# Conditioning work moved out of the inversion and the walk, attention outputs by token block, and memory-cell roots by halves

## The chip, the cores and the metric

The kernel runs on one core of a Trainium2 chip. A core has a matrix engine (PE), a vector engine (DVE), a scalar engine (ACT), GpSimd (POOL) and a sync engine (SP) that here only issues transfers. Each engine executes its own instructions in the order in which the program wrote them, and engines wait for one another with semaphores. The metric is device time in microseconds, the median of several executions; lower is better.

## The reference, cut to what matters

Two small transformers run one behind the other on 256 tokens of width 1024, in float32. The shape of the computation is this (abridged):

```python
h  = rms_norm(x, norm_a)                              # layer 0: RWKV-7 time mixing
r, wdn, k, v, adn, gp = ((h + xx * mu[i]) @ w_in[:, ...] ...)
def step(S, inp):                                      # over 256 tokens, 16 heads of 64
    sa = einsum('bhvk,bhk->bhv', S, kk_t)
    S  = S * d_t - sa[..., None] * b_t + v_t[..., None] * k_t
    y  = einsum('bhvk,bhk->bhv', S, r_t)
x = x + (groupnorm(y) * gn_w + gn_b + bonus) * silu(gp) @ w_out_a
kv = rms_norm(x, norm_kv) @ w_kv                       # layer 1: attention, gated, at1
x = x + (softmax(q k^T / 8) v * silu(gate)) @ w_out_b
ada = silu(c) @ ada_w[l] + ada_b[l]                    # second model: six modulation vectors a layer
h = rmsnorm(x, norm_g[0]) * (1 + sc1) + sh1
y = (rmsnorm(mlstm(q2, k2, v2, gates), head_g) * sigmoid(og)) @ a_w_out
x = x + g1 * rmsnorm(y);  x = x + g2 * rmsnorm(relu(h2 @ w1)**2 @ w2)
# second layer: latent attention (q_a, kv_a, q_b, kv_b), at3, wo_d, and the second MLP
```

## The kernel before

**Split matmuls.** A float32 product is made of three matmuls on fp32r parts: high by high, high by low, low by high (lines L453 to L455, and L463 to L465 for products that are written transposed). A weight must therefore be cut in two first. All weights come in one stream of 95 panels of 2 MB (128 partitions by 4096 values), which SP loads one after the other into a ring of four slots (L1298). The load of panel i waits until panel i-4, which had the same slot, is released; since SP works in order, a load that waits holds up all loads behind it. A panel is cut in two units of 2048 values. For each, ACT copies the high part into a page (`split`, L1362), DVE subtracts and leaves the low part in the ring slot itself (L2024), and PE then multiplies with both. A slot is released when PE has done its last product with the panel.

**Conditioning panels.** 28 of the 95 panels, called ada, hold weights of the modulation vectors and are used once, with a single row. 22 of them go through DVE, in four quarters each (`ada(n)`, L1998; in the list of panels `ada_rows`). Six go through PE: `ada_direct` (L598) is eight matmuls with the weights moving, in 2 groups of 64 columns or 4 groups of 32, written to one bank; ACT copies the bank (L1455), `ada_turned` (L613) turns it with eight narrow matmuls (four in the program), and ACT copies the result (L1448).

**The order of the program.** In time: projections of the RWKV layer; the inversion of the 64x64 triangular blocks, six levels (L763); the chunk walk (products S, y and U, with the state, L818 to L905); the output product wo_a; k1, q1, v1, g1; the attention at1; its output product wo_b; the transposed normed input hT_c and, from it, q2, k2, gates, v2 and og of the memory cell; the eight heads; wo_c; the first MLP (up and down panels by turns); the latent attention q_a, kv_a, q_b, kv_b with at3; wo_d; the second MLP. `split_tok` and `split_blocks` are two ways to run a product: the first takes a column half with both token blocks, the second takes token block 0 over all columns and then token block 1. With the second, work for the next stage on token block 0 can be put between the quarters of token block 1: `turn_block` (L535) writes the transpose of one token block, `transposes` (L560) of all.

**Before hT_c.** After wo_b, DVE adds the product to the residual X (`add_to_x`, L1984), ACT squares the sum (L1389) and takes the root (L1391, whose table is loaded by `warm_root`, L1395), DVE refines the root and scales (L1966), and PE transposes. ACT's instructions for the high parts of later panels (L1362) stand in the same queue. In the first model's walk SP holds ada panel 5 back until the inversion's product X, level 5, is finished (L1296).

## Time and profile before

| what | value |
|---|---|
| median of 3 runs | 1044.55 us (1044.28 to 1046.2) |
| the profiled execution | 1044.3 us |
| its span | 1042.4 us |
| PE busy | 992.4 us, 95% of the span |
| DVE busy | 745.6 us, 72% |
| ACT busy | 525.8 us, 50% |
| weights through the ring | 95 loads of 2 MB, mean DMA rate 197 GB/s |

PE is busy nearly all the time, so the table says where the time is bound but not which wait could go. The waits that are left lie at the joints between stages; they are read from timelines of single stretches, engine by engine. A timeline row gives the start, the length, the engine, the line, the operation with tiles and shape, how many instructions the row groups, and in brackets the idle time ahead of it with the engine and line that ended it. "issue" means that the profile shows nothing that was waited for.

### The profile page before, as it was taken

The page shows a single profiled execution, that of the slowest core. Times are in us where ns is not written, and L with a number is a line of the kernel's source. Part 1 is how long each engine was busy: PE and PEld are TensorE (multiplying, and loading weights), DVE is VectorE, ACT ScalarE, POOL GpSimd, SP SyncE. Part 2 cuts the span into 40 slices and gives each one's busy share as a digit, 9 for nine tenths or more (in the row PEclk, how much of TensorE's full clock was granted, in tenths as well). Part 3 has the DMA queues.
Part 4 walks back from the last instruction along what each step waited for, and adds up shares of the span by engine and source line. Part 5 has one row for each costly group of instructions (what it writes and reads, how often), then busy time and mean ns, then how long its engine had stood idle before and what let it go on. Part 6 is the DMA issues. An engine that isn't in the chain of part 4 may idle for free.

```text
span 1042.4 us, 19320 instructions
## 1 busy us (share of the span) xinstructions
PE 992.4 (95%) x8274; PEld 865.1 (83%) x8274; DVE 745.6 (72%) x1245; ACT 525.8 (50%) x798; POOL 36.5 (4%) x33
## 2 busy tenths in 40 slices
PE   5999999978999999999989999999999899999996
PEld 4788899977788888788857899999698788999995
DVE  6789889577889958636589666666587895664444
ACT  2358431316454677455366545454365855445441
POOL 0000044200000100000000000000000000000000
PEclk9999899989999999999999999999999999999999
DMA  9664410393455560564264477777646444576511
GB/s 382 246 284 161 162 43 4 129 401 123 160 214 217 217 243 12 232 243 162 81 242 162 168 288 301 292 283 273 232 182 226 178 162 162 177 299 251 173 71 41
DMA packets 15221, 205.33 MB, mean 197 GB/s; under 512 B 1816, under 2 KB 1816, under 8 KB 2976
## 3 DMA queue, kind: packets, MB, share of 16 engines
q1 hardware_dynamic: 14544, 202.48, 51.2%
q10 hardware_dynamic: 592, 1.61, 0.5%
q8 instruction: 66, 1.08, 0.4%
q14 instruction: 19, 0.16, 0.0%
HBM read 203.03 MB, written 1.05 MB: 196 GB/s over the span
## 4 chain that ended last, share of the span: by engine, by line
PE 85%; DVE 9%; ACT 2%; issue 2%; DMA 1%; SPq 0%; DVEq 0%; ACTq 0%
PE bank L453 20%; PE bank L454 20%; PE bank L455 20%; PE bank L763 5%; PE bank L402 4%; DVE slot_parts L2024 2%; PE bank L666 1%; PE bank L560 1%; PE bank L905 1%; PE bank L744 1%; PE bank L639 1%; DMA pc<-in_params 1%; PE bank L628 1%; PE bank L535 1%; ACT arena L1440 1%
## 5 line engine op out<-in xcount | busy, mean ns | idle before, releaser
L453 PE MATMUL bank<-page_parts 128*128 128x512 f32 (+3 forms) x1222 | 429.0, 351 | 8.1 <-DVE page_parts L2306 2.1
L2024 DVE TENSOR_TENSOR slot_parts<-ring,page_parts 128x2048 fp32r<-128x2048 f32 (+2 forms) x117 | 261.5, 2251 | 59.5 <-ACT page_parts L1362 58.8
L455 PE MATMUL bank<-page_parts 128*128 128x512 f32 (+2 forms) x750 | 291.2, 388 | 0.0
L454 PE MATMUL bank<-slot_parts,page_parts 128*128 128x512 f32 (+2 forms) x750 | 291.1, 388 | 0.0
L453 PEld LDWEIGHTS bank<-page_parts 128*128 128x128 f32 x1222 | 232.2, 190 | 38.6 <-issue 3.6
L1362 ACT ACTIVATE page_parts<-ring 128x2048 fp32r<-128x2048 f32 (+2 forms) x121 | 224.8, 1883 | 60.5 <-PE bank L455 29.5
L455 PEld LDWEIGHTS bank<-page_parts 128*128 128x128 f32 x750 | 141.5, 189 | 29.0
L454 PEld LDWEIGHTS bank<-slot_parts,page_parts 128*128 128x128 f32 x750 | 141.7, 189 | 26.6
L1440 ACT ACTIVATE arena<-bank 128x512 f32<-128x512 f32 (+2 forms) x134 | 74.2, 575 | 126.8 <-PE bank L455 66.9
L454 PE MATMUL bank<-page_parts 128*128 128x256 f32 x472 | 133.6, 283 | 0.0
L455 PE MATMUL bank<-page_parts,slot_parts 128*128 128x256 f32 x472 | 133.6, 283 | 0.0
L1998 DVE CUSTOM_DVE_ANT_0 ring<-ring,small 128x1024 f32<-128x1024 f32 x88 | 104.1, 1229 | 0.0
L454 PEld LDWEIGHTS bank<-page_parts 128*128 128x128 f32 x472 | 90.6, 192 | 0.5
L455 PEld LDWEIGHTS bank<-page_parts,slot_parts 128*128 128x128 f32 x472 | 90.6, 192 | 0.0
L2575 DVE TENSOR_TENSOR page_parts<-arena,page_parts 128x512 fp32r<-128x512 f32 x24 | 16.6, 693 | 80.6 <-ACT page_parts L1778 80.6
L1774 ACT ACTIVATE arena<-bank 128x512 f32<-128x512 f32 x24 | 14.3, 598 | 112.2 <-PE bank L455 112.2
L763 PE MATMUL bank<-arena 64*64 64x64 f32 x1792 | 53.0, 218 | 2.0 <-issue 2.0
L763 PEld LDWEIGHTS bank<-arena 64*64 64x64 f32 x1792 | 52.7, 135 | 2.1 <-issue 2.1
L402 PE MATMUL bank<-arena,ring 128*128 128x256 f32 x192 | 41.9, 380 | 0.0
L402 PEld LDWEIGHTS bank<-arena,ring 128*128 128x128 f32 x192 | 36.4, 190 | 5.2 <-DMA ring<-in_stream 0.3
L2254 DVE TENSOR_TENSOR arena<-arena,bank 128x512 f32<-128x512 f32 x36 | 24.1, 684 | 16.7 <-PE bank L763 16.4
L560 PE MATMUL bank<-cc,arena 128*128 128x128 f32 x142 | 19.3, 291 | 16.4 <-DVE arena L1966 13.3
(317 smaller groups left out, 1108.1 us busy)
## 6 DMA issues: line engine op xcount, KB each, us to landing
ring<-in_stream SPq DMA_DIRECT2D x95, 2048.0 KB, 8.3
arena<-in_x SPq DMA_DIRECT2D x2, 512.0 KB, 4.2
arena<-in_gn ACTq DMA_DIRECT2D x2, 512.0 KB, 4.4
out<-arena SPq DMA_DIRECT2D x2, 512.0 KB, 2.6
cc<-in_consts SPq DMA_DIRECT2D x1, 835.5 KB, 6.5
small<-in_cond ACTq DMA_DIRECT2D x1, 512.0 KB, 11.0
pc<-in_params SPq DMA_DIRECT2D x1, 287.0 KB, 6.8
arena<-in_head_sel ACTq DMA_DIRECT2D x1, 32.0 KB
```

What stands on the lines that cost most here:

```text
L402: ins = mm(b[:, half * T:(half + 1) * T], weights[:, k, ct * P:(ct + 1) * P], src[:, k, :], start=(k == 0), stop=(k == k_tiles - 1))
L453: mm(out, a[0], b[0], start=start, stop=False)
L454: mm(out, a[0], b[1], start=False, stop=False)
L455: return mm(out, a[1], b[0], start=False, stop=stop)
L560: ins = nc.tensor.transpose(b[:, jj * T + tb * P:jj * T + (tb + 1) * P], src[:, tb, j * P:(j + 1) * P], ident)
L763: ins = mm(b[q * LC:(q + 1) * LC, j * LC:(j + 1) * LC], lhs(q, j), rhs(q, j), start=True, stop=True)
L1362: act(unit_parts(n)[0], unit_values(n)[1], ACT.Copy).then_inc(ac.step("w_hi"), 1)
L1440: act(dst, bank(product)[:, 0:n].rearrange("p (a b) -> p a b", a=dst.shape[1]) if len(dst.shape) == 3 else bank(product)[:, 0:n], kw.get(" ...
L1998: V.tensor_tensor_reduce(W, W, cond_row, 1.0, 0.0, ALU.mult, ALU.add, accum_out=ADA[:, at:at + 1]).then_inc(dv.step("ada_done" if ct == 3 ...
L2024: tt(unit_parts(n)[1], lo, hi, ALU.subtract).then_inc(dv.step("w_lo"), 1)
L2254: tt(dst[:, g], dst[:, g], bank((name, l, g))[:, :].rearrange("p (j t) -> p j t", j=8), ALU.subtract).then_inc(dv.frees((name, l, g)), 1)
L2575: tt(AF_LO[:, n % 2, 2 * i:2 * i + 2, :], a, hi, ALU.subtract).then_inc(dv.step("relu2"), 1)
```

## The change

**Inversion and walk.** DVE's ada quarters inside the inversion's first levels are gone, and four are made behind level 4; the walk has four instead of twelve; PE's conditioning panel between walk and wo_a is gone. SP no longer holds ada panel 5, but wo_a's second panel, until the walk's product S of chunk 2 is finished. Fewer panels lie between g1 and wo_a.

**wo_b and v2.** wo_b runs by token block; the transposes of hT_c's token block 0 stand between the halves of its token block 1. v2 comes first in the memory cell, also by token block, with hT_c's second token block between; then gates, spread, q2, k2, og. A conditioning panel is multiplied at at1's end, ahead of o1T, and turned within wo_b. Its ring slot lies between wo_b's two panels.

**at3 and wo_d.** Likewise a conditioning panel at at3's end, ahead of o3T, turned within wo_d; the modulation is computed behind the first low parts of the second MLP.

**Memory cell's end.** Inverse roots are taken by halves of the heads, the first while heads still run; scaling by the root and by the gate is one operation for each head and token block; the low and high parts of wo_c are cut earlier; the second conditioning panel uses four groups.

**First MLP.** One more ada panel is worked in. The number of panels, 95, and how many go through DVE and PE do not change; their order in the ring does.

```diff
--- before.py
+++ after.py
@@ -753,7 +768,7 @@
             grams(1)
             turn("at", lambda j: AR[:, j, 0, :])
             project_rows("g", G_PAGES, 1)
-            ada(6)
+            ada(4)
             turn("bt", lambda j: bhat[:, j, :])
             def tiles64(product, lhs, rhs):
...
             rotation["at"] = 2
-            ada_direct(groups=4)
             turn_block("yT", Yr, 0, lambda g: (sem("y_gated"), g + 1))
             stage[0] = "attention"
             def beside_wo_a(tb, n):
...
-                elif (tb, n) == (1, 0):
+                if (tb, n) == (1, 0):
                     turn_block("yT", Yr, 1, lambda g: (sem("y_gated"), 2 + g + 1))
                 elif (tb, n) == (1, 2):
                     turn_block("hT_b", XN, 0, lambda g: (sem("xn"), 3))
...
+            stage[0], reserved = "wo_b", []
+            loaded = block_panels("wo_b", from_first(15, 16, 3, 10), lambda: reserved.append(direct_panel()))
             attention("at1", NH, HD, scores1, V1)
+            ada_direct(reserved[0], groups=4)
             transposes("o1T", O1, ready=lambda i: (sem("o1"), 1 + i // 3))
-            stage[0] = "wo_b"
-            for half in range(2):
-                split_tok(("wo_b", half), split_parts(O1_PAGES), first_of(15, 16, 3), wait=("o1T_split", 0) if half == 0 else None)
+
+            def beside_wo_b(tb, n):
+
+                if (tb, n) == (0, 2):
+                    ada_turned()
+                elif (tb, n) == (1, 2):
+                    turn_block("hT_c", XN, 0, lambda g: (sem("xn"), 5))
+
+            def beside_v2(tb, n):
+
+                if (tb, n) == (0, 2):
+                    turn_block("hT_c", XN, 1, lambda g: (sem("xn"), 6))
+
+            split_blocks("wo_b", split_parts(O1_PAGES), from_first(15, 16, 3, 10), lambda tb, k: (sem("o1T_split"), k // 2 + 1), beside_wo_b,
+                         loaded=loaded)
             def spread(i):
...
@@ -1104,49 +1128,41 @@
             rotation["banks"] = list(range(8))
-            ada_direct()
-            pe.wait_ge(sem("xn"), 6)
-            transposes("hT_c", XN)
-            ada_turned()
             stage[0] = "mlstm"
-            for name in ("q2", "k2"):
-                split_T((name,), split_parts(MLSTM_PAGES), first_of(6, 14, 11), wait=("hT_c_split", 0) if name == "q2" else None)
-                if name == "q2":
-                    ada(1)
...
@@ -1180,7 +1196,7 @@
                     mm(b[:, 129:258], w[:, T:T + P], V2[:, 1, g, :], start=False, stop=True).then_inc(filled(("num", g)), 1)
             rotation["banks"] = kept
             ada_direct()
-            ada_direct()
+            ada_direct(groups=4)
             transposes("h2T", H2, ready=lambda i: (sem("h2"), 1 + i // 2))
             ada_turned()
             mlp(0, "wo_c", split_parts(H2_PAGES), "h2T_split", lambda tb, n: ada_turned() if (tb, n) == (0, 2) else None)
@@ -1279,8 +1295,9 @@
             pe.wait_ge(sem("zeros"), 6)
             attention("at3", MH, DV, scores3, V3)
+            ada_direct(groups=4)
             transposes("o3T", O3, ready=lambda i: evacuated(("at3", "O", i)))
-            mlp(1, "wo_d", split_parts(O3_PAGES), "o3T_split", lambda tb, n: None)
+            mlp(1, "wo_d", split_parts(O3_PAGES), "o3T_split", lambda tb, n: ada_turned() if (tb, n) == (0, 2) else None)
         @block.sync
@@ -1293,8 +1310,8 @@
                 if i >= SLOTS:
                     sp.wait_ge(*order[i - SLOTS][1])
-                if name == ("ada_rows", 5):
-                    sp.wait_ge(*finished(("X", 5, 3)))
+                if name == ("wo_a", 1):
+                    sp.wait_ge(*finished(("S", 2)))
                 sp.dma_start(ring[:, i % SLOTS, :], stream[i]).then_inc(sem(f"slot_loaded{i % SLOTS}"), 16)
             for tb in range(TB):
                 sp.wait_ge(sem("final"), tb + 1)
...
-            page_used.update({6: finished(("o1T", 3)), 14: finished(("at1", "O", 3)), 11: finished(("wo_b", 1, 1))})
-            split(unit_of["q2", 0] + 1)
+            page_used.update({6: finished(("o1T", 3)), 14: finished(("at1", "O", 3)), 1: finished(("at1", "O", 3)), 2: (sem("o1"), 2),
+                              11: finished(("wo_b", 1, 1))})
+            split(unit_of["v2", 1] + 1)
             warm_root()
-            x_squares("wo_b")
-            ada_direct()
-            mod_scaled("hT_c", 0, hT2)
-            ada_turned()
-            for i in range(2):
-                split(ahead(("q2", i)))
-                pair([d[:, 2 * i:2 * i + 2, :] for d in Q2T_OF], ("q2", i))
-            for i in range(2):
-                copy(K2T[:, 2 * i:2 * i + 2, :], ("k2", i))
+            for tb in range(TB):
+                x_block("wo_b", tb)
+                p, (scale, bias) = ("hT_c", tb, 0), MODS[0]
+                act_.wait_ge(sem("mod"), 1)
+                act_.wait_ge(*finished(p))
+                for j in range(4):
+                    act(hT2[:, j, tb * P:(tb + 1) * P], bank(p)[:, j * P:(j + 1) * P], ACT.Identity, scale=scale[:, j:j + 1],
+                        bias=bias[:, j:j + 1]).then_inc(ac.frees(p) if j == 3 else ac.step(), 1)
+            for tb in range(TB):
+                for half in range(2):
+                    copy(V2[:, tb, 4 * half:4 * half + 4, 0:DV], ("v2", half, tb))
+            page_used.update({13: finished(("hT_c", 1, 1)), 8: finished("gates")})
             gb = par("gate_b")
             act_.wait_ge(*finished("gates"))
             act(i_row[0:8, :], bank("gates")[0:8, 0:T], ACT.Identity, bias=gb[0:8]).then_inc(ac.step(), 1)
...
@@ -1834,22 +1853,24 @@
                 if h == 4:
                     for tb in range(TB):
                         copy(G1[:, tb, 0:512], ("og", 0, tb))
+                if h == 5:
+                    split(unit_of["wo_c", 0])
+                if h == 7:
+                    act_.wait_ge(*ac.last)
+                    act(G1[:, :, 0:512], G1[:, :, 0:512], ACT.Sigmoid).then_inc(ac.step("og_half"), 1)
                 if h >= 2:
                     h_squares(h - 2)
-                if h == 6:
-                    split(unit_of["wo_c", 0])
-            act_.wait_ge(*ac.last)
-            act(G1[:, :, 0:512], G1[:, :, 0:512], ACT.Sigmoid).then_inc(ac.step("og_half"), 1)
-            h_squares(MH - 2)
             for tb in range(TB):
                 copy(G1[:, tb, 512:1024], ("og", 1, tb), func=ACT.Sigmoid)
+            h_squares(MH - 2)
             h_squares(MH - 1)
             page_used.update({p: finished(("num", MH - 1)) for p in (3, 4, 12, 14)})
-            split(unit_of["wo_c", 0] + AHEAD)
+            split(unit_of["wo_c", 0] + 1)
             ada_direct()
             scaled("h2T", H2T, par("head_g"))
             page_used[2] = (sem("h2"), 2)
+            split(unit_of["wo_c", 1])
             ada_turned()
             ada_direct()
             split(unit_of["wo_c", 1] + 1)
...
             split(unit_of["wo_d", 0] + AHEAD)
+            ada_direct()
             plain("o3T", O3T)
             split(unit_of["wo_d", 1] + 1)
+            ada_turned()
             warm_root()
             mlp(1, "wo_d")
...
@@ -2253,9 +2280,9 @@
                         dve.wait_ge(*finished((name, l, g)))
                         tt(dst[:, g], dst[:, g], bank((name, l, g))[:, :].rearrange("p (j t) -> p j t", j=8),
                                       ALU.subtract).then_inc(dv.frees((name, l, g)), 1)
-                    if l < 3 and g % 2:
-                        ada(1)
                 beside(l)
+                if l == 4:
+                    ada(4)
             def pairs_of(a, hp):
                 return a.rearrange("p (j h v) -> p j h v", j=8, h=2)[:, :, hp, :]
...
-                    ada(6)
+                    ada(4 * c)
                 if c == 2:
                     split(unit_of["wo_a", 0])
                 p = ("S", c)
...
@@ -2583,16 +2610,17 @@
                     split(unit_of["cq"] + 1)
-            norm()
-            ada(2)
-            split_h("hT_c", MLSTM_PAGES)
-            for n in range(4):
-                next_unit(("q2", 0))
-                if n == 0:
-                    ada(2)
-                elif n == 1:
-                    modulation(4, 6, ())
-                    gate_column(0)
+            modulation(4, 6, ())
+            gate_column(0)
+            u = unit_of["v2", 0]
+            for tb in range(TB):
+                add_to_x("wo_b", (tb,))
+                split(u + 2 * tb)
+                norm_block(tb)
+                split(u + 2 * tb + 1)
+                split_rows("hT_c", MLSTM_PAGES, 0, tb)
+            split(unit_of["q2",] + 1)
+            ada(4)
             dve.wait_ge(sem("gate_ln"), 1)
             stt(f_row[0:8, :], f_row[0:8, :], 0.0, t_row[0:8, :], ALU.min, ALU.subtract).then_inc(dv.step(), 1)
...
@@ -2659,19 +2696,17 @@
                     dve.wait_ge(*dv.last)
                     if g >= 1:
                         finish_head(g - 1)
-                if h == 7:
+                if h == 5:
                     split(unit_of["wo_c", 0])
+                elif h == 6:
+                    head_roots(0)
             finish_head(MH - 1)
             dve.wait_ge(sem("og_half"), 1)
-            gate_half(0)
+            gated_heads(0)
+            head_roots(1)
             dve.wait_ge(*evacuated(("og", 1, 1)))
-            gate_half(1)
-            dve.wait_ge(*dv.last)
-            rsqrt(stat[:, 0, :], stat[:, 0, :], 1.0 / DV, EPS)
-            for half in range(2):
-                h = H2[:, :, half * 512:(half + 1) * 512].rearrange("p b (h d) -> p b h d", d=DV)
-                tt(h, h, h_sq[:, :, 4 * half:4 * half + 4].unsqueeze(3).to_broadcast([P, TB, 4, DV]), ALU.mult).then_inc(dv.step("h2"), 1)
-            split_h("h2T", H2_PAGES)
+            gated_heads(1)
+            split_h("h2T", H2_PAGES, between=lambda: split(unit_of["wo_c", 0] + 1))
             split(unit_of["wo_c", 1] + 1)
             modulation(6, 10, (1,))
             mlp(0, "wo_c")
```

The three places below are where the order of instructions moved. On SP, ahead of the walk, each row is a load, and in brackets what it waits for (`ada_done`: DVE has used up a conditioning panel; `bank_full`N: PE has filled bank N again, here as the release of the slot, and in the first row before, the inversion's X as well). Before:

```order
L1298 DMA ring<-in_stream 128x4096 [waits bank_full7]
L1298 DMA ring<-in_stream 128x4096 [waits bank_full5,bank_full1]
L1298 DMA ring<-in_stream 128x4096 [waits ada_done] x6
L1298 DMA ring<-in_stream 128x4096 [waits bank_full2]
L1298 DMA ring<-in_stream 128x4096 [waits bank_full0]
L1298 DMA ring<-in_stream 128x4096 [waits bank_full1]
L1298 DMA ring<-in_stream 128x4096 [waits bank_full2]
L1298 DMA ring<-in_stream 128x4096 [waits bank_full3]
```

After:

```order
L1315 DMA ring<-in_stream 128x4096 [waits bank_full1]
L1315 DMA ring<-in_stream 128x4096 [waits ada_done]
L1315 DMA ring<-in_stream 128x4096 [waits bank_full6,ada_done]
L1315 DMA ring<-in_stream 128x4096 [waits ada_done] x2
L1315 DMA ring<-in_stream 128x4096 [waits bank_full6]
L1315 DMA ring<-in_stream 128x4096 [waits bank_full7]
L1315 DMA ring<-in_stream 128x4096 [waits bank_full0]
L1315 DMA ring<-in_stream 128x4096 [waits bank_full1]
```

Before, the load that waits for the inversion has six behind it that wait for nothing but DVE's use of conditioning panels; now two loads, ada panel 5 and wo_a's first, go ahead of the held one (`bank_full6`, the walk's S).

On ACT at the end of wo_b, `slot_loaded`N is the arrival of a panel in ring slot N; `w_hi` copies go from ring to page, the squares go from arena to arena (L1389 before, L1695 after, where token blocks are squared one by one), and L1455 copies a conditioning row. Before:

```order
L1362 ACTIVATE page_parts<-ring 128x2048 [waits bank_full3,slot_loaded2]
L1362 ACTIVATE page_parts<-ring 128x2048 [waits bank_full6,slot_loaded2]
L1395 ACT_TABLE_LOAD
L1395 ACTIVATE small<-cc 128x1
L1389 ACTIVATE arena,small<-arena 128x1024 [waits bank_free6,bank_free4]
L1389 ACTIVATE arena,small<-arena 128x1024 [waits bank_free7,bank_free5]
L1391 ACTIVATE small<-small,cc 128x2 [waits x_sq]
L1455 ACTIVATE cc<-bank 128x512 [waits bank_full0]
```

After:

```order
L1379 ACTIVATE page_parts<-ring 128x2048 [waits bank_full2,slot_loaded3]
L1379 ACTIVATE page_parts<-ring 128x2048 [waits bank_full6,slot_loaded3]
L1379 ACTIVATE page_parts<-ring 128x2048 [waits bank_full6,slot_loaded0]
L1379 ACTIVATE page_parts<-ring 128x2048 [waits o1,slot_loaded0]
L1412 ACT_TABLE_LOAD
L1412 ACTIVATE small<-cc 128x1
L1695 ACTIVATE arena,small<-arena 128x1024 [waits bank_free4,bank_free3]
L1697 ACTIVATE small<-small,cc 128x1 [waits x_sq]
L1813 ACTIVATE arena<-bank,ADA,MOD 128x128 [waits bank_full0,mod]
L1813 ACTIVATE arena<-bank,ADA,MOD 128x128 x3
```

Four copies, the last two of a panel in slot 0, stand before the table load and the square of token block 0; before there were two, of a panel in slot 2.

On PE, the same place. `xn` is DVE's scaled X, `o1T_split` the parts of the attention's output. Before, the rows that follow wo_b:

```order
L598 MATMUL bank<-ring,small 64x512 [waits slot_loaded1,bank_free0]
L598 MATMUL bank<-ring,small 64x512 x7
L560 MATMUL bank<-cc,arena 128x128 [waits bank_free1,xn]
L560 MATMUL bank<-cc,arena 128x128 x3
L560 MATMUL bank<-cc,arena 128x128 [waits bank_free2]
```

After, from the end of wo_b's first column half of token block 1:

```order
L456 MATMUL bank<-page_parts 128x512
L454 MATMUL bank<-page_parts 128x512 [waits o1T_split]
L455 MATMUL bank<-slot_parts,page_parts 128x512
L456 MATMUL bank<-page_parts 128x512
L550 MATMUL bank<-cc,arena 128x128 [waits xn,bank_free0]
L550 MATMUL bank<-cc,arena 128x128 x3
L550 MATMUL bank<-cc,arena 128x128 [waits xn,bank_free1]
L550 MATMUL bank<-cc,arena 128x128 x3
L454 MATMUL bank<-page_parts 128x512
```

The transposes now stand inside wo_b: the second half of token block 1 (L454 at the end) is queued behind the wait for `xn`.

## Rows read from the trace of the kernel before

**Rows 1.** Page, part 1: busy us (share of the span) and instructions of each engine.

```profile
PE 992.4 (95%) x8274; PEld 865.1 (83%) x8274; DVE 745.6 (72%) x1245; ACT 525.8 (50%) x798; POOL 36.5 (4%) x33
```

**Rows 2.** Windows of PE: start:end, length, busy (matmuls), granted clock, DMA share, GB/s.

```profile
146.00:198.00 52.00, 52.00 (x1777) 1.00 0.07 22
208.00:210.00 2.00, 2.00 (x78) 1.00 1.05 451
214.00:216.00 2.00, 2.00 (x45) 0.50 1.03 442
224.00:230.00 6.00, 5.53 (x110) 0.50 0.98 371
236.00:240.00 4.00, 2.53 (x48) 0.63 0.30 123
404.00:418.00 14.00, 14.00 (x62) 1.00 0.17 47
```

**Rows 3.** Timeline of PE in the walk: start, length, operation, [idle before and releaser].

```profile
206.68 1.73 PE L763 MATMUL bank<-arena 64*64 64x64 f32 x52 [2.00 <-issue]
...
212.63 0.79 PE L832 MATMUL bank<-arena 64*64 64x64 f32 x18 [2.13 <-issue]
...
224.47 1.23 PE L843 MATMUL bank<-arena 64*64 64x64 f32 x19 [2.32 <-issue]
...
237.47 1.65 PE L861 MATMUL bank<-arena,cc 64*64 64x64 f32 x25 [1.98 <-issue]
```

**Rows 4.** Page, parts 3, 5 and 6: fetch queue, costliest groups, weight loads.

```profile
q8 instruction: 66, 1.08, 0.4%
...
L453 PE MATMUL bank<-page_parts 128*128 128x512 f32 (+3 forms) x1222 | 429.0, 351 | 8.1 <-DVE page_parts L2306 2.1
...
ring<-in_stream SPq DMA_DIRECT2D x95, 2048.0 KB, 8.3
```

**Rows 5.** Timeline of PE: transposes after an idle, then the stretch before q2.

```profile
11.68 3.65 PE L560 MATMUL bank<-cc,arena 128*128 128x128 f32 x16 [11.68 <-DVE arena L1966]
...
430.48 1.97 PE L560 MATMUL bank<-cc,arena 128*128 128x128 f32 x16 [1.01 <-DVE arena L1966]
...
432.28 0.95 PE L613 MATMUL bank<-cc 128*128 128x1 f32 x8
...
433.93 0.35 PE L463 MATMUL bank<-page_parts 128*128 128x256 f32 x1 [0.69 <-DVE page_parts L2071]
```

**Rows 6.** Timeline of ACT at the end of wo_b.

```profile
411.49 3.71 ACT L1362 ACTIVATE page_parts<-ring 128x2048 fp32r<-128x2048 f32 x2
...
415.21 1.28 ACT L1395 ACT_TABLE_LOAD   x1
...
423.99 1.06 ACT L1389 ACTIVATE arena<-arena 128x1024 f32<-128x1024 f32 x1 [7.28 <-DVE arena L1984]
```

**Rows 7.** Timeline of DVE at at1's end and before hT_c.

```profile
401.18 0.69 DVE L2405 TENSOR_TENSOR arena<-bank,small 128x512 f32<-128x512 f32 x1
...
429.01 1.42 DVE L1966 TENSOR_SCALAR arena<-arena,small 128x1024 f32<-128x1024 f32 x2
```

**Rows 8.** Timeline of PE after the memory cell.

```profile
524.01 7.09 PE L598 MATMUL bank<-ring,small 128*64 128x512 f32 x32
...
531.90 2.20 PE L560 MATMUL bank<-cc,arena 128*128 128x128 f32 x16 [0.80 <-DVE arena L2673]
...
540.03 0.50 PE L453 MATMUL bank<-page_parts 128*128 128x512 f32 x1 [1.31 <-DVE slot_parts L2024]
```

**Rows 9.** Timeline of ACT, then of PE, at the first MLP's end.

```profile
731.83 2.87 ACT L1362 ACTIVATE page_parts<-ring 128x1536 fp32r<-128x1536 f32 x2 [2.69 <-DMA ring<-in_stream]
...
744.71 0.60 ACT L1425 ACTIVATE arena<-bank 128x512 f32<-128x512 f32 x1 [4.07 <-PE bank L455]
...
754.01 1.97 PE L560 MATMUL bank<-cc,arena 128*128 128x128 f32 x16 [0.64 <-DVE arena L1966]
```

**Rows 10.** Timeline of DVE at at3's end.

```profile
825.13 0.69 DVE L2405 TENSOR_TENSOR arena<-bank,small 128x512 f32<-128x512 f32 x1
```

145 lines of the change are left out of this document (81 added, 64 removed).

## The prediction

> **What bounds the kernel now.** I read the page first: PE is busy 992.4 of 1042.4 us [rows 1], so only about 50 us of it is waiting, plus whatever PE does at half clock. Then I read PE's timeline stage by stage for its gaps, and for each gap on a joint the timelines of the engine that ended it. The reader is to see three things. First, in the inversion PE has no gap: 1777 matmuls, busy all 52 us, clock 1.00, with DMA nearly idle [rows 2]. Second, in the walk, with DMA saturated, PE stops four times for about 2 us each with "issue" as the cause [rows 3], and the granted clock falls to 0.50, 1.2 of 2.4 GHz, for parts of it [rows 2]. Third, the joints (attention end to wo_b, wo_b to q2, heads to wo_c, MLP to latent attention) each cost under 2 us of gap [rows 5, 8, 9]; they are tuned so that every load lands, is cut by ACT and then DVE, and is ready in time. So what the change does to the order of loads and of ACT's queue matters more than the work it moves.
>
> **Inversion and walk, a gain.** The profile's fetch queue brought 66 packets, 1.08 MB, 16 KB each [rows 4]. PE has 8274 matmuls and as many weight loads [rows 1], 16,548 instructions; divided by 66 that is 251 a packet, so PE's instructions come by this queue. I read the four gaps of 2.00, 2.13, 2.32 and 1.98 us [rows 3], 8.4 us together, as PE waiting for a packet behind ring traffic: they are about a packet of instructions apart, and where DMA is at 0.07 there is none [rows 2]. After a gap the clock falls. At full clock 2 us held 78 matmuls, at 0.50 the same 2 us held 45: 0.85 us lost. In 224 to 230, 110 matmuls took 5.53 us busy; at 39 a microsecond they need 2.8, so 2.7 lost. In 236 to 240, 48 took 2.53, 1.3 lost [rows 2]. That is 4.85 us, about 5.4 with the edges of the slow stretches. The change lets no load run there: up to 8.4 + 5.4 = 13.8 us. But two ring loads and the group-norm rows, about 5 MB, now run at the start of the inversion, some 13 us. Matmuls there run at 1777/52 = 34 a microsecond, so a packet (about 125 matmuls with their weight loads) lasts 3.7 us and three fetches fall into the stretch. Bounds: no stall, or three of 2.1 us and one slow-clock stretch of 1.5, 7.8 us. I take two and one slow stretch, 5.7, since three out of about four such fetches stalled in the walk, but some of this traffic is not at full rate. Net **+8.1 us**, bounds +3 (part of the walk's gaps stays) and +13.8. DVE's removed quarters in the inversion give nothing: PE is never idle there. PE's removed 2.7 us ahead of wo_a also give nothing: wo_a waits for DVE's low parts of y (L2306) [rows 4], and DVE's work there is unchanged; if that cover were gone it would be worth those 2.7.
>
> A rule speaks against this term. In the trace PE waits in the walk only. The Trainium skill, page "Runtime: NRT & Kernel Launch", section "Instruction fetch mechanics", says that the sequencer fetches the next 16 KiB block while it executes the current one, so that crossing a boundary is mostly hidden. By it the walk's gaps are not fetches and loads neither cost nor give here. The trace agrees in the inversion and not under load [rows 2, 3]. It is one of the rivals.
>
> **at1's end to the memory cell, the decisive loss.** Before, attention's last gather ends at 401.87 [rows 7], and q2 starts at 433.93 [rows 5]. After, step by step:
> Conditioning on PE uses the bank that waits for that gather; half of a two-group panel's 7.09/2 = 3.55 [rows 8] is 1.8: to 403.8. The o1T transposes, 1.97 [rows 5]: 405.8. With ACT's copy and DVE's first part, wo_b starts near 406.3. Token block 0 is 48 matmuls at 0.226 us (62 in 14 us [rows 2]), 10.8, plus the turned conditioning 0.95 [rows 5]: 418.1. Two quarters of token block 1, 5.4: T = 423.5. Here PE's next instruction waits for `xn` of token block 0.
> That wait is long. ACT's queue holds four copies of v2's panels before the square that `xn` needs. The last two are of v2's second panel, which goes to slot 0, wo_b's first panel's slot. That slot is released by PE's last product with that panel, which is token block 1's: at T. So the load starts when PE stops. After T: 8.3 us for the load [rows 4]; two copies 3.71; table load and warm root 1.5; square 1.06 plus 0.2 for its read-out [rows 6]; root 0.3 and DVE's refinement 0.8 (both estimates, from such small operations at about 0.2 each); one token block of scaling, 0.7 (two are 1.42 [rows 7]). Sum 16.6: PE resumes at 440.1. After 11.68 us without work, 16 transposes took 3.65 us, against 1.97 when PE had been busy [rows 5]; so after this idle I add 1.7 for the slow clock. Then transposes 1.0 and the other two quarters 5.4: v2 starts at 448.2 to 449. I take 449: **-15.1 us** against 433.93. What is queued behind: the second half of wo_b on PE, token block 1's addition and square, and every later load. Bounds: -13 (copies faster because the load ahead is long there) and -18 (load slowed by the next one beside it).
>
> **Memory cell.** hT_c's second token block is now within v2: another 1.0 us of transposes [rows 5], and the cuts of og delay the heads by about 0.2: **-1.3**, bounds 0 and -2. At the end of the heads, the second conditioning panel at four groups saves 1.8 on PE, and earlier cuts of wo_c can take away part of the gaps of 0.80 and 1.31 [rows 8]; the roots by halves keep DVE as the last to end. Bounds 0 and 1.8 + 0.80 + 1.31 = 3.9; I take the middle, **+2.1**.
>
> **First MLP and latent attention.** The ring's order shifts by one. At the MLP's start, two panels wait for a release one panel later and land late by what 8.3 us of load and a copy of 1.9 (half of 3.71) leave uncovered: between 0 and about 2 each, taken **-2.3** in all. At its end q_a now waits for the down panel before the last, not for the last up panel. The last down panel's 48 matmuls (10.8 us) end just behind ACT's square at 744.71 [rows 9], so that release is about 734.4; q_a lands at 742.7 instead of just before 731.83 [rows 9]. ACT's two copies of it, 2.87, and DVE's two low parts, 3.4, stand before the four squares and the norm: copies end at 745.6, low parts at 747.6 to 748, and the norm's last multiply, due then, is behind two more; I make it **-3.7** at the transposes of 754.01 [rows 9]. Bounds 0 (the conditioning on PE covers) and -5.
>
> **at3 and wo_d.** at3's own cuts of wo_d are late by part of a load: **-0.6**, bounds 0 and -1.6. At its end conditioning, 1.8, waits as above for the last gather at 825.82 [rows 10], and o3T after it, less what the transposes had to wait anyway: -1.5. On PE the turned conditioning costs 0.95, and ACT's copy of it holds the table load and the cuts, 1.6 more, before the second MLP's first token-block transposes: **-4.05** together, bounds -2 and -5.
>
> **Sum.** 8.1 - 15.1 - 1.3 + 2.1 - 2.3 - 3.7 - 0.6 - 4.05 = -16.85. Against the profiled execution's 1044.3 us that is 1061.2; the median of the runs is 1044.55, so the profile is 0.25 under it. I predict **1061 us**.
>
> **Rivals.** (1) *The wait inside wo_b isn't there*: if v2's second panel's slot is free early enough, by 418.1 less the 16.6 us' share of load and copies, near 406, then `xn` is ready at T, and the block order pays: v2 would start near 423.5 + 1.0 + 5.4 = 430. Then this term is +3.9 and the sum is +2.2: **1042 us**, faster. For it: every other joint is timed so. Against it: the slot's last reader is the very matmul behind which PE waits. (2) *The losses behind the memory cell are covered* by PE's conditioning and DVE's slack: without -2.3 - 3.7 - 0.6 - 4.05 the time is **1050.5**. (3) *Loads don't matter for PE's issue* in walk or inversion, or the inversion pays as much as the walk gains: the first term is 0 to +1 and the time **1068.5**. That is also the time by the rule of the Trainium skill named above. (4) *The change does not free the walk*: nothing loads there by SP's new hold, so I give this no chance of its own.
>
> **Chances and range.** Forecast 0.55; (2) 0.15; (3) 0.18; (1) 0.12, of which a third ends within 0.2% of before (about what a measurement of this kernel can tell from no change). The bounds of the large terms (walk +13.8, wait -13) reach 1052 on the fast side and those of the other side about 1069. The range is 1048 to 1069: it takes in (2) and most of (3), and leaves out (1). Faster by over 0.2%: 0.08; within 0.2%: 0.05; slower by over 0.2%: 0.87.
>
> **What would show it.** Right: a single PE gap of 13 to 18 us inside wo_b, ended by DVE's scaling, with the square's idle ended by a copy whose own idle was ended by a ring load; no "issue" gap of 2 us in the walk, some near the inversion's start; transposes of hT_d and of the second MLP late by 3 to 4 us against the stage's start. Wrong: a short gap in wo_b, which makes rival (1); 2 us gaps left in the walk without loads; a gap ahead of wo_a that takes up the walk's gain.

## The result

The changed kernel takes 1066.18 us in the median (1064.46 to 1067.22, four runs); the kernel before took 1044.47 beside it. The ratio is 1.0199 with a 95% interval of 1.0181 to 1.0217. The forecast was 1061 us, slower, with a range of 1048 to 1069. By the time alone the result is nearer to the third rival's 1068.5 than to the forecast; what decides between them is the stages below. The later runs were made on other chips, where the kernel before took 1045.1 to 1046.1, so below a run is told by its ratio to the kernel before that ran beside it; 0.001 is about 1 us. A gain over the changed kernel is the difference of two such ratios, known to 2 to 3.5 us either way, so where it is that small the reading rests on the stretch of the trace that the edit touches.

PE's busy time did not move (992.8 us for 992.4 [rows 1]); the loss is all in its idle time (71.8 us for 50.0). The page of the changed kernel, its parts 1 and 4 (the chain that ended last, shares of the span by engine):

```profile
PE 992.8 (93%) x8274; PEld 863.9 (81%) x8274; DVE 748.9 (70%) x1282; ACT 524.5 (49%) x799; POOL 34.8 (3%) x33
...
PE 78%; DVE 9%; DMA 5%; ACT 4%; issue 2%; SPq 0%; DVEq 0%; ACTq 0%
```

The chain now has 5% on DMA, 1% before. PE's windows (columns as in [rows 2]) show the inversion's start, its rest, the walk, the end of wo_b, what followed it, and the memory cell's end:

```profile
146.00:166.00 20.00, 16.95 (x495) 0.91 0.66 258
166.00:198.00 32.00, 32.00 (x1106) 1.00 0.02 5
205.00:225.00 20.00, 19.30 (x665) 1.00 0.02 5
414.00:434.00 20.00, 3.27 (x16) 0.63 0.53 210
433.00:436.00 3.00, 2.89 (x11) 0.50 0.00 0
541.00:550.00 9.00, 6.50 (x28) 0.62 0.74 316
```

The walk, 205 to 225, now has DMA at 0.02 and a clock of 1.00 where [rows 2] had DMA near 1.0 and a clock down to 0.50; the inversion's start is the place with traffic, and PE is busy there 17 of 20 us. In 414 to 434 PE did 3.3 us of work, and the granted clock behind it was 0.50 (1.2 of 2.4 GHz).

PE's timeline of the changed kernel at the joints:

```profile
155.26 5.53 PE L778 MATMUL bank<-arena 64*64 64x64 f32 x127 [1.94 <-issue]
...
161.89 6.22 PE L778 MATMUL bank<-arena 64*64 64x64 f32 x205 [1.10 <-issue]
...
245.27 0.77 PE L454 MATMUL bank<-page_parts 128*128 128x512 f32 x1 [1.28 <-DVE page_parts L2333]
...
398.88 0.47 PE L454 MATMUL bank<-page_parts 128*128 128x512 f32 x1 [0.66 <-DVE page_parts L2098]
...
433.11 1.94 PE L550 MATMUL bank<-cc,arena 128*128 128x128 f32 x8 [16.73 <-DVE arena L2002]
...
441.05 0.39 PE L454 MATMUL bank<-page_parts 128*128 128x512 f32 x1
...
540.86 1.06 PE L575 MATMUL bank<-cc,arena 128*128 128x128 f32 x8 [1.92 <-DVE arena L2659]
...
545.54 0.76 PE L454 MATMUL bank<-page_parts 128*128 128x512 f32 x1 [2.50 <-issue]
...
568.59 1.06 PE L550 MATMUL bank<-cc,arena 128*128 128x128 f32 x8 [1.17 <-DVE arena L2002]
...
610.26 0.35 PE L454 MATMUL bank<-page_parts 128*128 128x256 f32 x1 [1.25 <-DVE slot_parts L2049]
...
770.51 2.14 PE L575 MATMUL bank<-cc,arena 128*128 128x128 f32 x16
...
840.24 0.52 PE L643 MATMUL bank<-cc,arena 128*128 128x128 f32 x3 [0.74 <-ACT arena L1680]
...
870.11 1.06 PE L550 MATMUL bank<-cc,arena 128*128 128x128 f32 x8 [1.46 <-DVE arena L2002]
```

Two of the same places in the kernel before, wo_a's first product and the first MLP's first transposes:

```profile
252.98 0.47 PE L453 MATMUL bank<-page_parts 128*128 128x512 f32 x1 [1.07 <-DVE page_parts L2306]
...
558.75 1.06 PE L535 MATMUL bank<-cc,arena 128*128 128x128 f32 x8 [1.17 <-DVE arena L1977]
```

The rows of [rows 3] with 2 us of "issue" are gone from the walk (the longest left is 0.34); two, of 1.94 and 1.10, stand at the start of the inversion. The largest wait of the program is the one of 16.73 us inside wo_b, ended by DVE's scaling. ACT's timeline there:

```profile
424.81 3.71 ACT L1379 ACTIVATE page_parts<-ring 128x2048 fp32r<-128x2048 f32 x2 [15.06 <-DMA ring<-in_stream]
...
428.54 1.28 ACT L1412 ACT_TABLE_LOAD   x1
...
429.94 1.04 ACT L1695 ACTIVATE arena<-arena 128x1024 f32<-128x1024 f32 x1
```

ACT stood idle 15.06 us until a ring load landed, copied two units of v2's second panel in 3.71, loaded the table, and only then squared token block 0.

With the same work met at the same place of both traces, the loss of each stage is a difference of differences. Times are PE's starts in us:

| stage, and the work at its end | before | after | gained or lost | forecast |
|---|---|---|---|---|
| to wo_a's first product | 252.98 | 245.27 | +7.7 | +8.1 |
| to the memory cell's first product (q2, now v2) | 433.93 | 441.05 | -14.8 | -15.1 |
| to the end of the heads (conditioning on PE) | 524.01 | 532.41 | -1.3 | -1.3 |
| to the first MLP's first transposes | 558.75 | 568.59 | -1.4 | +2.1 |
| to its third up panel | 597.99 | 610.26 | -2.4 | -2.3 |
| to the transposes for the latent attention | 754.01 | 770.51 | -4.2 | -3.7 |
| to at3's last head | 822.21 | 840.24 | -1.5 | -0.6 |
| to the second MLP's first transposes | 847.90 | 870.11 | -4.2 | -4.05 |
| span | 1042.4 | 1064.6 | 0 | 0 |

### The profile page after: what moved, and what is told of

The parts are those of the page before. It is cut to its first block, busy times and chain, and to the rows that moved or that the text cites. A ratio compares the mean times of both kernels' runs of the same rounds, so it can differ in the third digit from the quotient of the medians.

```text
span 1064.6 us, 19367 instructions
## 1 busy us (share of the span) xinstructions
PE 992.8 (93%) x8274; PEld 863.9 (81%) x8274; DVE 748.9 (70%) x1282; ACT 524.5 (49%) x799; POOL 34.8 (3%) x33
## 4 chain that ended last, share of the span: by engine, by line
PE 78%; DVE 9%; DMA 5%; ACT 4%; issue 2%; SPq 0%; DVEq 0%; ACTq 0%
PE bank L454 19%; PE bank L456 19%; PE bank L455 19%; PE bank L778 5%; DMA ring<-in_stream 5%; PE bank L403 4%; DVE slot_parts L2049 2%; PE bank L681 1%; ACT page_parts L1379 1%; PE bank L575 1%; PE bank L550 1%; PE bank L759 1%; PE bank L613 1%; DMA pc<-in_params 1%; PE bank L654 1%
## 5 line engine op out<-in xcount | busy, mean ns | idle before, releaser
L454 PE MATMUL bank<-page_parts 128*128 128x512 f32 (+2 forms) x1238 | 435.2, 351 | 10.5 <-issue 2.5
L456 PE MATMUL bank<-page_parts 128*128 128x512 f32 (+2 forms) x750 | 292.2, 390 | 0.0
L454 PEld LDWEIGHTS bank<-page_parts 128*128 128x128 f32 x1238 | 236.0, 191 | 41.0 <-issue 9.3
L456 PEld LDWEIGHTS bank<-page_parts 128*128 128x128 f32 x750 | 142.1, 189 | 29.3
L455 PE MATMUL bank<-page_parts 128*128 128x256 f32 x488 | 138.1, 283 | 0.0
L456 PE MATMUL bank<-page_parts,slot_parts 128*128 128x256 f32 x488 | 138.1, 283 | 0.0
L455 PEld LDWEIGHTS bank<-page_parts 128*128 128x128 f32 x488 | 93.6, 192 | 0.5
L456 PEld LDWEIGHTS bank<-page_parts,slot_parts 128*128 128x128 f32 x488 | 93.6, 192 | 0.0
L2602 DVE TENSOR_TENSOR page_parts<-arena,page_parts 128x512 fp32r<-128x512 f32 x24 | 16.6, 692 | 69.7 <-ACT page_parts L1790 69.7
L1333 POOL TENSOR_TENSOR arena<-arena,cc 128x512 f32<-128x512 f32 x20 | 27.1, 1377 | 168.4 <-DVE arena L2241 136.6
```

What stands on the lines that cost most here:

```text
L454: mm(out, a[0], b[0], start=start, stop=False)
L455: mm(out, a[0], b[1], start=False, stop=False)
L456: return mm(out, a[1], b[0], start=False, stop=stop)
L1333: nc.gpsimd.tensor_tensor(CT[:, g], PB[:, g // 2, g % 2, :, 0, :], level[:, l:l + 1, :].to_broadcast([P, 8, LC]), ALU.mult).then_inc(sem(" ...
L2602: tt(AF_LO[:, n % 2, 2 * i:2 * i + 2, :], a, hi, ALU.subtract).then_inc(dv.step("relu2"), 1)
```

## The experiments

All take the changed kernel and alter one thing, unless said otherwise.

**The copies of v2's second panel behind the squares.** The theory was that the order of ACT's queue, not the panel or the block order, makes the wait in wo_b.

```diff
-            split(unit_of["v2", 1] + 1)
+            split(unit_of["v2", 0] + 1)
             warm_root()
             for tb in range(TB):
                 x_block("wo_b", tb)
+                if tb == 1:
+                    split(unit_of["v2", 1] + 1)
...
                 add_to_x("wo_b", (tb,))
-                split(u + 2 * tb)
+                if tb == 0:
+                    split(u)
                 norm_block(tb)
```

> The changed kernel, with ACT's two copies of v2's second panel behind the squares of both token blocks, and DVE's low parts of it behind the norm of token block 1. My theory: PE's wait of 16.73 us inside wo_b is the load of that panel, which starts only when PE stops, standing in ACT's queue ahead of the square. Then the wait falls under 1 us, the slow clock behind it goes too, and the time is 1066.2 - 17 = 1048 to 1050 us. Rival: the panel itself is late wherever it is copied, since its slot is released inside wo_b; then the wait moves to v2's second half, where PE arrives about 12 us after the release while load, copy and low part take 8.4 + 1.9 + 2.25 = 12.5 us alone and up to 17 us with a second load beside it: 4 to 6 us stay and the time is 1053 to 1055 us. Second rival: the chain of addition, square and norm needs the time anyway: 4 us stay inside wo_b, also 1053 us.

Measured: 1.0021 (1.0010 to 1.0031), so 1.8%, some 18.6 us, came back, a little more than the theory gave. ACT's square, then PE's transposes and PE's first product with v2's second panel in this run:

```profile
410.58 1.06 ACT L1695 ACTIVATE arena<-arena 128x1024 f32<-128x1024 f32 x1 [0.50 <-DVE arena L2011]
...
415.05 1.03 PE L550 MATMUL bank<-cc,arena 128*128 128x128 f32 x8
...
428.02 0.50 PE L454 MATMUL bank<-page_parts 128*128 128x512 f32 x1 [0.16 <-DVE slot_parts L2051]
```

ACT's idle ahead of the square is 0.50 us, ended by DVE's addition; the transposes start with no wait, and PE's wait for the late panel is 0.16 us. Both rivals fall: the panel's load and cut were hidden by 13 us of PE's work (415.05 to 428.02) as soon as nothing urgent stood behind its copies. The rest of the change is then 0.1 to 0.3% slower than the kernel before.

**Loads back in the walk.** The question is what made the walk faster: loads that no longer run there, or conditioning that DVE and PE no longer do.

```diff
                 if name == ("wo_a", 1):
-                    sp.wait_ge(*finished(("S", 2)))
+                    sp.wait_ge(*finished(("X", 5, 3)))
```

> The changed kernel, in which SP holds wo_a's second panel only until the inversion's last product (X, level 5), no longer until the walk's S of chunk 2: three weight loads (wo_a's second, k1's two) then run during the walk, and nothing else changes; DVE's and PE's conditioning work stays out of the walk. My theory: the walk's gain comes from loads not running beside PE's instruction fetches. Then gaps of about 2 us with no named releaser come back in the walk, three or so in some 18 us, and slow clock after them: 5 to 9 us lost, 1071 to 1075 us. Rival: the gain comes from the conditioning quarters that DVE no longer does in the walk and from PE's conditioning panel behind it; then nothing is lost and the time is 1066 us. By the rule in the Trainium skill's page Runtime: NRT & Kernel Launch, section Instruction fetch mechanics, that crossing a block boundary is mostly hidden, it is also 1066 us.

Measured: 1.0265 (1.0236 to 1.0293), about 7 us slower than the change. The walk's window, and PE's timeline in the walk and at wo_a's first product:

```profile
205.00:225.00 20.00, 15.06 (x444) 0.87 0.57 213
```

```profile
212.96 1.73 PE L778 MATMUL bank<-arena 64*64 64x64 f32 x52 [1.44 <-issue]
...
220.29 1.22 PE L847 MATMUL bank<-arena 64*64 64x64 f32 x18 [3.50 <-issue]
...
243.08 1.79 PE L920 MATMUL bank<-arena 64*64 64x64 f32 x54 [1.02 <-issue]
...
253.28 0.47 PE L454 MATMUL bank<-page_parts 128*128 128x512 f32 x1 [1.28 <-DVE page_parts L2333]
```

The loads bring DMA to 0.57 in this window, and PE three gaps of 1.44, 3.50 and 1.02 us without a releaser and a clock of 0.87. wo_a starts at 253.28, 8.0 us later than in the changed kernel, though no conditioning is back; 1.35 of that lies ahead of the walk, where the inversion starts later and its second gap is longer in this trace (1.91 us for 1.10). From the first row of L789 (L804 after the change), ahead of the walk, to the walk's last product (L905; L920) it takes 48.45 us before, with 7 loads' bytes in it, 35.54 in the changed kernel with 0.6, and 42.37 here with 3.0: three loads take back 6.8 of the 12.9 us. No run brings back the other four. But the waits for DVE in the walk are as short before (one of 0.78) as after (0.78 and 0.29), and from the walk's last product to wo_a it is 6.0 us before and 5.7 after, so the conditioning that DVE and PE no longer do there can have given about 0.3 us.

What PE waits for in those gaps the profile's rows don't name, but the trace holds the start and length of each packet of the fetch queue of [rows 4]. In the undisturbed inversion of the kernel before, packets of 16 KB start every 3.4 to 4.1 us; in its walk the four gaps of [rows 3] fall at packets that start 5.8 to 7.5 us behind the one before, and PE resumes 1.4 to 1.6 us behind the end of each. The two gaps at the inversion's start of the changed kernel and the three above end in the same way, 1.3 to 1.5 us behind a packet's end. The packets themselves take no longer than in the inversion (0.9 to 1.1 us for 0.9 to 1.4); they start late. So PE waits for instructions there. The rule of the Trainium skill ("Runtime: NRT & Kernel Launch", "Instruction fetch mechanics"), that block crossings are mostly hidden, holds in the changed kernel's trace where DMA is idle (32 us of the inversion without a gap) and not where ring loads run (gaps of 1.02 to 3.50 us above).

**One load less at the inversion's start.**

```diff
-                if name == ("wo_a", 1):
+                if name == ("wo_a", 0):
                     sp.wait_ge(*finished(("S", 2)))
```

> The changed kernel, in which SP holds wo_a's first panel, not its second, until the walk's S of chunk 2: one load less at the start of the inversion. My theory: the two gaps at the inversion's start (1.94 and 1.10 us) and the slow clock between them are fetches beside loads; with 2 MB less there one gap and part of the slow clock go, 1.5 to 3 us earlier at the walk's end; but behind the walk four loads instead of three must land before k1, and wo_a's first product waits for a load of 8.4 us, two copies and low parts from S on, so that 0 to 3 us of it are lost again: 1063.5 to 1067 us. Rival: the start of the inversion is slow for another reason (the products g before it); then its gaps stay and only the loss behind the walk is seen: 1068 us or more.

Measured: 1.0276 (1.0247 to 1.0304), 8 us slower than the changed kernel, beyond what the theory gave and in the rival's range, but without the rival's sign: of the gaps at the inversion's start one is gone. PE's window at the inversion's start, PE's two waits, and ACT's copy of wo_a's first unit:

```profile
146.00:166.00 20.00, 17.88 (x558) 1.00 0.46 161
```

```profile
156.35 6.16 PE L778 MATMUL bank<-arena 64*64 64x64 f32 x195 [2.12 <-issue]
...
226.32 1.08 PE L858 MATMUL bank<-arena 64*64 64x64 f32 x29 [0.78 <-DVE arena L2344]
...
244.32 1.65 PE L858 MATMUL bank<-arena 64*64 64x64 f32 x26 [11.25 <-DVE arena L2344]
...
239.43 1.91 ACT L1379 ACTIVATE page_parts<-ring 128x2048 fp32r<-128x2048 f32 x1 [10.85 <-DMA ring<-in_stream]
```

The first half was right: one gap instead of two, clock 1.00 instead of 0.91, and the walk's product of L858 at 226.32 instead of 229.68 in the changed kernel. The second half I had missed: wo_a's first copy and low part stand in ACT's and DVE's queues within the walk, and with the load late they hold DVE's scaling of the state for 11.25 us. It is the same fault as at wo_b, made anew.

**The conditioning row first at the memory cell's end.** In the changed kernel wo_c's first product waits 2.50 us with no releaser named. It needs the bank that held the second conditioning row. ACT's rows there:

```profile
542.97 1.93 ACT L1379 ACTIVATE page_parts<-ring 128x2048 fp32r<-128x2048 f32 x1
...
544.82 0.62 ACT L1472 ACTIVATE cc<-bank 128x512 f32<-128x512 f32 x1
```

The row's copy ends at 545.44, behind a copy for wo_c that the change put ahead of it; PE starts at 545.54.

```diff
-            split(unit_of["wo_c", 1])
             ada_turned()
             ada_direct()
+            split(unit_of["wo_c", 1])
             split(unit_of["wo_c", 1] + 1)
```

> The changed kernel, where ACT copies the second conditioning row at the memory cell's end before, not behind, the high part of wo_c's third unit. My theory: wo_c's first matmul waits 2.50 us for the bank of that row, which ACT frees at 545.44 behind a copy of 1.93. Then the wait falls to about 0.6 us and some of the slow clock behind it goes: 1062.5 to 1064.5 us. Rival: the row in the trace that names no releaser is PE's own instruction supply under ring loads; then the wait stays at 2.5 and the time at 1066 us.

Measured: 1.0181 (1.0166 to 1.0196), about 1.9 us better, which the two intervals alone don't tell from nothing. By the traces it is 2.0 us from the conditioning at the end of the heads to the first MLP's transposes (34.20 for 36.18). The wait of PE is now 1.03:

```profile
544.83 0.77 PE L454 MATMUL bank<-page_parts 128*128 128x512 f32 x1 [1.03 <-issue]
```

The row's copy ends at 544.73, and PE starts 0.10 us behind it as it did in the changed kernel; no packet of the fetch queue falls near this wait in either trace. So the wait was for the bank, not for instructions, though the profile calls both "issue".

**The memory cell's end as it was.** Roots of all heads at once, wide operations for gate and root, two groups for the conditioning, cuts of wo_c in their old places; the rest of the change stays.

```diff
+            gate_half(0)
             dve.wait_ge(*evacuated(("og", 1, 1)))
-            gated_heads(1)
+            gate_half(1)
...
+            rsqrt(stat[:, 0, :], stat[:, 0, :], 1.0 / DV, EPS)
...
```

> The changed kernel with the memory cell's end as before: roots of all heads at once, gate and root as separate wide operations, two groups for the second conditioning panel, wo_c's cuts where they were. From the wait ahead of the sixth pair of heads' weights to the first token-block transposes of the first MLP it took 53.56 us before and 54.95 after; with the second conditioning row copied first it took 52.66. My theory: the new end is worth about 1 us by itself (DVE's chain to the last gated head is 6.6 us for 7.2), and the 2.50 us wait for the row's bank takes it and 1.4 more. Then this kernel takes 53.6 us there and about 1064.8 us in all. Rival: the new end is worth nothing and only the loads at this place differ; then the stretch takes 52.7 us or less, 1063.9 us.

Measured: 1.0180 (1.0156 to 1.0204), not to be told from the changed kernel. By the trace the stretch takes 54.19 us (513.68 to 567.87), 0.8 less than in the changed kernel and 0.6 more than before:

```profile
513.68 0.47 PE L454 MATMUL bank<-page_parts 128*128 128x512 f32 x1 [1.21 <-ACT arena L1457]
...
540.43 2.20 PE L575 MATMUL bank<-cc,arena 128*128 128x128 f32 x16 [0.81 <-DVE arena L2714]
...
567.87 1.06 PE L550 MATMUL bank<-cc,arena 128*128 128x128 f32 x8 [1.24 <-DVE arena L2000]
```

It is more than either theory expected: the new end with the row copied late costs about 0.8 us against the old one, while with the row copied first (52.66 us) it was 1.5 better. What the other 0.6 us to the kernel before are, no run takes apart. Neither theory is settled to a microsecond; that the new end as it was changed isn't worth the 2.1 us that I gave it is.

**The same in the improved kernel** (the four edits below, with the old end):

> The kernel of the four edits with the memory cell's end as before. The four edits together took 0.9964 of the kernel before, 53.95 us in the stretch named in the experiment beside this one. My theory: the new end with the row copied first is worth about 1 us less than its 53.95 shows, since there a slow-clock stretch fell on its transposes; so the stretch is 53.6 us and the whole within 0.1% of the four edits: ratio 0.995 to 0.998. Rival: the new end is a loss also there; then the ratio is 0.992 to 0.995.

Measured: 0.9972 (0.9956 to 0.9987), against 0.9964 (0.9950 to 0.9978) with the new end; stretches of 53.69 and 53.95 us. No difference can be told here, and the new end is 0.3 us worse by the stretch, where with the row copied first alone it was 1.5 us better. So what the new end is worth with the row copied first stays open, between about -0.3 and +1.5 us.

**at3's transposes ahead of the conditioning.**

```diff
-            ada_direct(groups=4)
             transposes("o3T", O3, ready=lambda i: evacuated(("at3", "O", i)))
+            ada_direct(groups=4)
...
                 split(first + 1)
+                if l == 1:
+                    ada_turned()
                 y_block(branch, 0)
...
+            plain("o3T", O3T)
             ada_direct()
-            plain("o3T", O3T)
             split(unit_of["wo_d", 1] + 1)
-            ada_turned()
```

> The changed kernel with the conditioning panel at the third attention's end behind, not ahead of, the transposes of its output, on PE and on ACT, and ACT's copy of the turned conditioning behind the table load and the cut of the second MLP's panel. My theory: the conditioning ahead of the transposes and ACT's wait for the turned row cost 4 us between attention and the second MLP; of these 2 to 3 come back: 1063 to 1064 us, wo_d 0.6 us earlier and the token-block transposes 2 to 3 us earlier. Rival: the lateness there is that of the ring's order (wo_d's panels arrive later), and only the 0.6 us come back: 1065.6 us.

Measured: 1.0170 (1.0153 to 1.0187), about 3 us better, as the theory had it. PE's rows:

```profile
838.32 0.52 PE L643 MATMUL bank<-cc,arena 128*128 128x128 f32 x3 [0.74 <-ACT arena L1680]
...
841.99 1.97 PE L575 MATMUL bank<-cc,arena 128*128 128x128 f32 x16 [1.57 <-DVE arena L2433]
...
865.85 1.03 PE L550 MATMUL bank<-cc,arena 128*128 128x128 f32 x8
```

From at3's last head to the second MLP's transposes it is 27.5 us (838.32 to 865.85), 29.9 in the changed kernel and 25.7 before: 2.3 of the 4.2 us lost there come from where conditioning was put; where the rest comes from no run shows.

**q_a's cuts behind the norm, and the ring order.** Two ways at the loss ahead of the latent attention. The first moves ACT's copies and DVE's low parts of q_a:

```diff
-                if l == 0:
-                    split(unit_of["cq"] + 1)
                 y_squares(lambda half, tb: ("mlp", l, tb, half))
                 if l == 0:
+                    split(unit_of["cq"] + 1)
                     x_squares()
...
-                if l == 0:
-                    split(unit_of["cq"] + 1)
...
+            split(unit_of["cq"] + 1)
             norm()
```

> The changed kernel with ACT's copies of q_a's panel behind the four squares of the first MLP's output, and DVE's low parts of it behind the norm's last multiply. My theory: these two cuts, of a panel that lands 11 us later than before, hold the norm by about 4 us; then the transposes for the latent attention come 3 to 4 us earlier and the time is 1062 to 1063 us. Rival: the low parts are then late for the q_a product itself, a wait of 3 us appears ahead of it, and the time stays within 1 us of 1066.

The second leaves the queues and moves one conditioning panel in the ring:

```diff
-        ada_before_down = ((1, 8), ())
+        ada_before_down = ((1, 7), ())
```

> The changed kernel with the first MLP's additional conditioning panel one product earlier in the ring, ahead of the last but one down panel instead of behind it. q_a's panel then takes the slot of that conditioning panel, which DVE releases some 10 us earlier, instead of the down panel's. Putting ACT's and DVE's cuts of q_a behind the norm gave back 2.4 us. My theory: the lateness at the first MLP's end is all from q_a's load, because it waits for a release 11 us later than before; then the 3.3 us wait inside PE's conditioning goes and the transposes come about 4 us earlier: 1061.5 to 1062.5 us. Rival: the cuts' place in the queues matters, not the landing; then it stays at 1066.

Measured: 1.0177 (1.0162 to 1.0192) and 1.0172 (1.0146 to 1.0198), 2.3 and 2.8 us better, neither clear of its interval; the traces have to tell. DVE's low parts and PE's transposes of the first, then PE's rows of the second:

```profile
761.34 3.43 DVE L2048 TENSOR_TENSOR slot_parts<-ring,page_parts 128x1536 fp32r<-128x1536 f32 x2
...
767.01 3.46 PE L575 MATMUL bank<-cc,arena 128*128 128x128 f32 x16 [2.50 <-DVE arena L1990]
```

```profile
738.31 0.47 PE L454 MATMUL bank<-page_parts 128*128 128x512 f32 x1 [1.45 <-DVE slot_parts L2049]
...
760.89 6.22 PE L613 MATMUL bank<-ring,small 128*64 128x512 f32 x26
...
769.62 1.97 PE L575 MATMUL bank<-cc,arena 128*128 128x128 f32 x16 [0.64 <-DVE arena L1991]
```

In the first the squares no longer wait, but the low parts (3.43 us) now stand between the residual and the norm, so PE still waits 2.50: from the conditioning behind the MLP's last product to the transposes it is 10.62 us (756.39 to 767.01), 12.88 in the changed kernel (757.63 to 770.51). In the second the same stretch is 8.73 us (760.89 to 769.62), as before the change (745.28 to 754.01), so the loss at this joint is all from the order of the ring; but the last down panel but one now comes late in its turn, a new wait of 1.45 us at 738.31. The theory was right on the joint and blind to that wait.

**Four edits together**: the late copies, the row first, at3's transposes first, the ring order.

> The changed kernel with four edits together: copies of v2's second panel behind the squares (as in the first experiment), the second conditioning row's copy first at the memory cell's end, the third attention's transposes ahead of its conditioning, and the ring order of the seventh experiment. If the four losses are independent, as my sum by stages takes them to be, the gains add: 1066.2 - 18.8 - 1.4 - 2.5 - 4 = 1039 to 1041 us, below the kernel before (1044.5). Rival: they cover one another (a later stage waits for a load or for DVE that the earlier wait had given time), and 1 to 4 us of them do not add: 1042 to 1045 us.

Measured: 1041.82 us where the kernel before took 1046.07 beside it, 0.9964 (0.9950 to 0.9978). Within the intervals the gains add (the four single ones taken from 1.0199 leave 0.9947, so up to 2 us of them may not), and this version is 0.4% faster than the kernel before. The transposes for the latent attention start at 747.04 in its trace, 754.01 before.

```profile
747.04 1.97 PE L575 MATMUL bank<-cc,arena 128*128 128x128 f32 x16 [0.64 <-DVE arena L1994]
```

## Why the prediction was right, and where it was off

- **The wait inside wo_b** was read rightly in cause, place and size: 16.6 us worked out, 16.73 measured, ended as described, and the slow clock behind it too. It is no luck of the sum: PE stops at 416.38, ACT's copies start 8.43 us later (8.3 in the sum) and take 3.71 (3.71), table load and warm root 1.4 (1.5), and from the square to PE's transposes it is 3.17 (3.06). The first experiment shows that ACT's order made it. The rival that the wait isn't there fell.
- **Inversion and walk**: +7.7 for +8.1, and each half is near the sum: 12.9 us gained in the walk for 13.8, 5.0 lost in the inversion (57.43 us for 52.39) for 5.7. The gaps left the walk and two stand at the inversion's start; the loads are the cause, as putting three back shows. DVE's removed quarters gave nothing that the waits in the walk show, as the sum had it.
- **The step that failed is the memory cell's end**, +2.1 in the sum, -1.4 measured, 3.5 of the 5.3 us between sum and result. I had taken the middle between 0 and all that PE could gain, and left a loss out. DVE sets the end here, and its chain is hardly shorter, 6.7 us for 7.3: two scalings of eight small operations with the second half's root between them stand where two wide multiplies by the gate, one root and two wide multiplies by the root stood. Before, then after:

```profile
525.59 2.37 DVE L2623 TENSOR_TENSOR arena<-arena 128x1024 f32<-128x1024 f32 x2
...
530.52 2.36 DVE L2673 TENSOR_TENSOR arena<-arena,small 128x1024 f32<-128x1024 f32 x2
```

```profile
534.00 2.18 DVE L2659 SCALAR_TENSOR_TENSOR arena<-arena,small 128x128 f32<-128x128 f32 x8
...
536.10 0.16 DVE L1948 TENSOR_SCALAR small<-small 128x8 f32<-128x8 f32 x1
...
538.52 2.19 DVE L2659 SCALAR_TENSOR_TENSOR arena<-arena,small 128x128 f32<-128x128 f32 x8
```

  The eight operations take 2.18 us for each half, and a root step takes 0.16 or 0.17 on eight columns, hardly less than the 0.17 or 0.18 on sixteen before. And I had not followed the change's move of wo_c's copy ahead of the conditioning row on ACT to the bank that PE needs next: 2.50 us, with a slow clock behind it (0.62 in 541 to 550). Copying the row first gave back 2.0 of the 3.5 us. I followed who waits for an engine, and not who waits for a bank.
- **First MLP and latent attention**: -2.4 for -2.3 and -4.2 for -3.7. For the second, the mechanism (q_a's load one release later, its cuts ahead of the squares) is what the two experiments undo. For the first the trace has PE's waits of 0.65 and 1.25 us, both ended by DVE's low parts, where before there was none; no run undoes them.
- **at3 and wo_d**: -4.2 for -4.05, the mechanism shown for 2.3 of it. at3 itself lost 1.5 for 0.6: mis-sized; no run takes it apart.
- **Losses covered by other work** (the second rival) and **loads without effect** (the third) both fell: no stage gave a loss back, and the first term is +7.7.
- **The range**: the two bounds named for its fast side (walk +13.8, wait -13) come to 1053.4 and not 1052; 1048 was wide enough for either.

## What to carry to other kernels

When a copy for a later stage is queued ahead of a small operation that the critical engine waits for, ask when its load can start, not only how long it takes: here the load's slot came free at the moment the critical engine stopped, so 8.4 us of load and 3.7 of copies came ahead of the 4.6 that the operation's own chain takes, 16.7 us of idle in all. In a ring that one queue fills, changing the order by one place moves the landing of every later panel to another release; follow each to the instruction that it holds up, and the banks too. Compare two traces by the same work in both, stage by stage: gains and losses of 8 and 15 us hide behind one total.

## What the runs showed of the hardware

Ring loads beside a stream of short matmuls cost PE time though it used nothing of them: three loads, 6 MB, brought three gaps of 1.0 to 3.5 us with no releaser and a lower granted clock (0.87 over 20 us), 6.8 us in all. Each gap ended 1.4 to 1.5 us behind the end of a 16 KB packet of the instruction fetch that had started late. The same name, "issue", stood over a wait for a bank. And a root of eight columns took DVE 2.4 us, one of sixteen 2.5.
